# Hybrid retention/conformer trunk layer: the two LayerNorm column means are moved later in the job list

### What does this kernel compute?

```python
h = rms_norm(x, n1_pre) * (1 + sc1) + sh1
q, k, v, g_ret, u_a, u_b, gate_ret, gate_conv = split(h @ w_in)
o = head_group_norm(bidirectional_retention(q, k, v, ...), gn_w)   # (o - mean) * rsqrt(var + eps) * w per head
ret_out = (silu(g_ret) * o) @ ret_w_out
u = depthwise_conv(u_a * sigmoid(u_b), cdw_w, cdw_b)               # width 31
u = silu(layer_norm(u, cln_w, cln_b))                              # mean and variance over the 1024 channels
conv_out = u @ conv_w_out
mixed = sigmoid(gate_ret) * ret_out + sigmoid(gate_conv) * conv_out
x = x + g1 * rms_norm(mixed @ w_mix_out, n1_post)
# then the ConvFFN: up-projection, conv of width 3, SwiGLU, down-projection, norm
```

### What does the change do?

The two LayerNorm jobs leave the loop over the heads. `ln_mean` goes between gate products 4 and 5, `ln_var` between 6 and 7. Nothing is added or removed, but banks 4 to 7 are dealt out anew from `gn_var 1` on.

```diff
         JOBS += [("gn_var", _h - 2)]
     if _h >= 1:
         JOBS += [("gn_mean", _h - 1)]
-    if _h >= 2:
-        JOBS += [(("ln_mean", "ln_var")[_h - 2], 0)]
 JOBS += [("gate_ret", 2), ("gate_conv", 2), ("gn_var", 2), ("gn_mean", 3), ("gate_ret", 3), ("gate_conv", 3), ("gn_var", 3)]
-JOBS += [(_kind, _k) for _k in range(4, KT) for _kind in ("gate_ret", "gate_conv")]
+for _k in range(4, KT):
+    if _k in (5, 7):
+        JOBS += [(("ln_mean", "ln_var")[_k // 7], 0)]
+    JOBS += [("gate_ret", _k), ("gate_conv", _k)]
 JOBS += [("ret_out", _k) for _k in range(KT)]
```

### What did one profiled run look like?

The page is one execution under the profiler, slowest core; times in us unless marked ns, Lnnn a source line. Parts: engine busy times, 40 slices in busy tenths (PEclk is TensorE's granted clock), DMA queues, the critical chain, the costliest instruction groups (busy, mean ns, idle before and its releaser), DMA issues.

```text
span 598.1 us, 9476 instructions; the slowest of 8 cores (589.7 to 598.1 us)
## 1 busy us (share of the span) xinstructions
PE 537.6 (90%) x3686; PEld 511.2 (85%) x3686; DVE 364.3 (61%) x856; ACT 188.5 (32%) x413; POOL 50.9 (9%) x63
## 2 busy tenths in 40 slices
PE   0079999999998999999999968999989999999992
PEld 0068797888887999999999968999979999999992
DVE  3677688788898569998899663013474444442002
ACT  7558823112121242242321246130333332332010
POOL 0020032304123010000000000000021000000002
PEclk9999999999999999999999987999998999999996
DMA  8997644456743946736348752797776777877741
GB/s 235 319 282 231 251 110 154 144 190 211 245 159 115 291 150 225 237 93 247 145 170 290 249 168 90 247 307 267 225 247 204 255 255 258 256 256 264 258 175 42
DMA packets 37934, 127.42 MB, mean 213 GB/s; under 512 B 3917, under 2 KB 8013, under 8 KB 37761
## 3 DMA queue, kind: packets, MB, share of 16 engines
q1 hardware_dynamic: 34673, 124.09, 63.1%
q10 hardware_dynamic: 3216, 2.71, 1.4%
HBM read 124.09 MB, written 2.70 MB: 212 GB/s over the span
## 4 chain that ended last, share of the span: by engine, by line
PE 72%; DVE 14%; DMA 7%; ACT 3%; SPq 2%; issue 1%; POOL 0%; POOLq 0%; DVEq 0%; ACTq 0%
PE ps L430 70%; DMA W<-chunks 7%; DVE acc L1061 3%; PE ps L473 1%; DVE K L1131 1%; SPq L420 1%; DVE K L1111 1%; DVE t L1109 1%; DVE t L1110 1%; DVE acc L1058 1%; SPq L415 1%; ACT conv_y L872 1%; DVE M L1144 0%; DVE gn_v L1256 0%; DVE m_tmp L1143 0%
## 5 line engine op out<-in xcount | busy, mean ns | idle before, releaser
L430 PE MATMUL ps<-hO,W 128*128 128x150 f32 (+1 forms) x768 | 113.0, 310 | 8.0 <-ACT sig_r L819 5.7
L430 PEld LDWEIGHTS ps<-hO,W 128*128 128x128 f32 x768 | 111.4, 198 | 8.5 <-ACT sig_r L819 5.9
L430 PEld LDWEIGHTS ps<-m,W 128*128 128x128 f32 x832 | 108.3, 191 | 4.8 <-issue 3.2
L430 PE MATMUL ps<-m,W 128*128 128x150 f32 x832 | 109.3, 293 | 2.7 <-POOL m L1000 2.0
L1198 DVE SCALAR_TENSOR_TENSOR conv_y<-u,vec,conv_y 128x150 f32<-128x150 f32 x240 | 70.1, 370 | 0.0
L1061 DVE SCALAR_TENSOR_TENSOR acc<-W,cs,acc 128x256 f32<-128x256 f32 x160 | 66.8, 491 | 0.0
L430 PEld LDWEIGHTS ps<-ones,acc 128*128 128x128 f32 x128 | 17.8, 208 | 36.1 <-DVE acc L1061 35.5
L430 PE MATMUL ps<-ones,acc 128*128 128x1 f32 x128 | 17.3, 256 | 33.9 <-DVE acc L1061 33.9
L1371 DVE SCALAR_TENSOR_TENSOR cv<-ps,vec,cv 128x148 f32<-128x148 f32 x44 | 16.4, 372 | 49.8 <-ACT cv L914 49.8
L430 PE MATMUL ps<-g,W 128*128 128x148 f32 x352 | 44.5, 289 | 0.0
L430 PEld LDWEIGHTS ps<-g,W 128*128 128x128 f32 x352 | 44.4, 190 | 0.0
(11 more groups left out here) (195 smaller groups left out, 731.4 us busy)
## 6 DMA issues: line engine op xcount, KB each, us to landing
W<-chunks SPq DMA_DIRECT2D x222, 512.0 KB, 4.9
x_all<-x_seq SPq DMA_DIRECT2D x8, 512.0 KB, 12.8
out_state<-st_sb ACTq DMA_DIRECT2D x8, 256.0 KB, 3.7
tab<-tab SPq DMA_DIRECT2D x1, 1821.0 KB, 12.5
xO<-x_mid ACTq DMA_DIRECT2D x1, 600.0 KB, 10.7
x_own<-x_own SPq DMA_DIRECT2D x1, 512.0 KB, 5.4
out_y<-y SPq DMA_DIRECT2D x1, 370.0 KB, 4.1
vec<-vec SPq DMA_DIRECT2D x1, 276.0 KB, 3.0
```

The costliest lines, as they stand in the source:

```text
L430: mm = lambda out, l, r_, start, stop: pe.matmul(out, l, r_, start=start, stop=stop)
```

### What were the times without the change?

| | |
|---|---|
| time, median of 3 | 599.86 us (598.66 to 619.46) |
| the profiled execution | 599.94 us; span of its slowest core 598.1 us (8 cores: 589.7 to 598.1) |
| PE / PEld busy | 537.6 us (90%) / 511.2 us (85%) |
| DVE / ACT / POOL busy | 364.3 (61%) / 188.5 (32%) / 50.9 (9%) |
| chain that ended last | PE 72%, DVE 14%, DMA 7%, ACT 3% |
| mean granted TensorE clock | 0.978 on the slowest core |

### Did it help?

The kernel now needs 1.5% less time.

| | before | after |
|---|---|---|
| time, median | 599.86 us (as above) | 590.12 us (589.64 to 592.34, 4 runs) |
| ratio | | 0.9852, 95% interval 0.9837 to 0.9868 |
| span of the slowest core (all 8) | 598.1 us (589.7 to 598.1) | 587.8 us (581.6 to 587.8) |
| PE / PEld busy | 537.6 / 511.2 us | 533.7 / 505.5 us |
| ACT busy, instructions | 188.5 us, 413 | 190.5 us, 415 |

The change makes the kernel 1.5% faster, which is 8.9 us of 599.86. It was forecast to take 592 us.

A forecast was written before the change was run, and what follows sets the result against it. The prediction took TensorE as the limit where the change acts: up to 12.3 us from old waits and slow clock, less 3.6 us new waits and 1 us slow clock, gives 7.7 us; 592 us expected, 8 in 10 between 588 and 597.5 us.

The forecast's parts named there:

- both old waits: TensorE's waits of 2.39 us at ln_var and 5.66 us at gate_ret 3; the move takes both away, 8.05 us.
- the wait is ScalarE's order: At gate_ret 3, 5.66 us: its bank waits for gate_ret 2's sigmoid, behind eight Silus (3.33 us) and a table load (1.28 us).
- The new waits: Group norms of heads 2 and 3: 0.5, 0.7, 1.3 us; ret_out 2 and 3's banks: about 1.1 us; 3.6 us given back.
- The slow clock: Granted clock 0.82 around the old waits; the move removes most of the 4.3 us lost, keeping 1 us.
- The 4.3 us of slow matmuls: Two gate jobs take 5.94 us, the next two 6.82 us, four 8.51 us at full clock: some 1.7 and 2.6 us lost.
- The sum: Whole kernel: 12.3 us of waits and slow clock, less 3.6 us new waits and 1 us slow clock, gives 7.7 us.
- the call: Whole kernel: faster by over 2% 0.1, within 2% 0.87, slower by over 2% 0.03.
- the way to end slower: Several short waits keep the clock low for all twelve gate products, adding about 25 us of matmul time, ending near 615 us.

### Why the forecast came near, and which steps were off

**The main cause.** In the kernel before, ScalarE ran the eight LayerNorm Silus (3.33 us), and waited for VectorE before them, ahead of the sigmoids of gates 2 and of the root of head 2's group norm. TensorE stood idle for 5.65 to 7.33 us at gate 3 behind that block. The change puts the block behind almost all gate products. With only the Silus moved, behind the sigmoids of all gates, and list and PSUM banks untouched, the stage from gn_var 1 to mix_out fell from 72.4 us (mean of the cores) to 65.5 us; the full change reaches 64.1 us. So 6.8 of 8.3 us come with ScalarE's order alone. Moving the two jobs and putting the Silus behind all sigmoids as well was not run. In the measured time the change gave 0.9852 of before (interval 0.9837 to 0.9868), 8.9 us.

**That both old waits go** was right. The 2.39 us at ln_var and the 5.66 us at gate_ret 3 behind the Silus, 8.05 us in all, are gone; gate_ret 3 keeps a short wait of 0.48 us behind another sigmoid, which is counted with the new ones below.

**That the wait is ScalarE's order and not a shortage of banks** was argued from the releaser and is now shown. With gates 3 in free banks the wait did not go; it appeared at gn_var 3 as 6.88 to 8.55 us and the stage became 1.5 us longer, since head 2's root was held by the same Silus.

**The new waits** were forecast at 0.5, 0.7, 1.3 and 1.1 us, 3.6 us together. TensorE's matmuls show 0.21, 0.48, 0.96 and 1.08 us, 2.73 us together, each at the place forecast. The forecast counted the old waits by the matmuls too, so this term was 0.9 us too large. By the weight loads, which stand idle a little longer at each restart, the new waits are 0.44, 0.71, 1.19 and 1.31 us, 3.65 us; but by them the old ones are 8.50 us and not 8.05 us.

**The slow clock** is the step of the sum that failed, by its size. The forecast kept 1 us of slow clock after the change; there is none. The granted clock is 1.00 from 346 to 386 us and gates 2 and 3 take 4.3 and 4.4 us on all eight cores. Without that allowance the forecast's own sum is 8.05 + 4.3 - 3.6 = 8.75 us, where 8.9 us was measured. That it comes so close is partly luck: the 0.9 us by which the new waits were put too high about equal what the sum left out (see the balance below). Of the difference between 592 us and the measured 590.12 us this is 1 us; the rest is not larger than the spread of runs (589.64 to 592.34 us).

**What the clock is worth alone** had been read too simply, in the forecast as in my expectation of the run that filled the waits with matmuls. The 4.3 us of slow matmuls are a gain only together with the waits. Before, gate_ret 3 starts 15.5 us behind gn_var 1 on every core, whether gate pair 2 ran at full clock (4.29 us, then a wait of 7.31 us) or not (5.94 + 5.66 us), for the wait ends when ScalarE is done. The first case is core 7 (timeline), the second is core 4, shown ahead of the forecast.

```profile
342.76 4.29 PE L430 MATMUL ps<-hO,W 128*128 128x150 f32 x32
354.87 5.79 PE L430 MATMUL ps<-hO,W 128*128 128x150 f32 x32 [7.31 <-ACT sig_r L819]
```

With matmuls of no use put into both waits (0.35 and 1.19 us of them were left) the clock stayed at 1.00, gates 3 fell from 5.79 to 7.31 us to 4.40 us, and the stage gained 0.8 us on average, as 0.96 us came back as a wait at gn_var 3.

**ln_mean's move** did not appear in the forecast as a term, for TensorE never waited at it in its old place. With ln_mean left there and ln_var moved, TensorE waits 2.60 us at gn_var 2 instead of 0.21 us and the stage is 2.4 us longer than after the full change: ln_mean's square on ScalarE (1.20 us) and its sums on VectorE stood ahead of head 1's root. The forecast never priced this; its end value did not need it, since it added up the waits of the full change.

**The sum and the call.** The sum said 7.7 us, 1.3%, and most of the chance lay on a change within 2%, which the measured 1.5% is. That wording hides that the sum already said a gain: the measured one is more than nine times the half-width of its interval, so it is small but real. What was feared as the way to end slower, a clock kept low by several short waits, did not occur: after the four short waits of the changed kernel the matmuls ran at full clock on all cores.

**The stage's balance** closes to within a microsecond. On the slowest cores (4 before, 0 after) waits and clock give 8.05 + 4.2 - 2.73 = 9.5 us and the stage from gn_var 1 to mix_out 72.65 - 64.07 = 8.58 us. Of the 0.9 us between, 0.26 us is ln_mean's matmul, which now lies inside the stage, and about 0.5 us is the weight loads' extra idle time (3.65 - 2.73 us at four restarts, less 0.45 us at the two of before); some 0.2 us I did not resolve.

**A rule that points the other way.** ScalarE now has 415 instructions instead of 413, two of them more table loads, as Silu and square root fall between sigmoids. The Trainium skill, "ScalarE: Activation LUTs", section "Table sets: the hidden batching unit", advises to batch activations by table set; by that alone the kernel should be slower. It is not, though ScalarE's busy time rose from 188.5 to 190.5 us. The loads are not free: in the trace after, one of 1.28 us runs right ahead of each of the two sigmoids that end the waits of 0.48 and 1.08 us. But what counted more was which work stood in ScalarE's queue ahead of the sigmoids and roots that TensorE waits for.

### What carries over to other kernels?

When a wait names a buffer or a bank, ask what stands ahead of its releaser in that engine's own order, and move that; with only the bank changed here the same wait came back one job pair later, and longer. Count slow-clock matmuls as a gain only where no wait behind them ends at another engine's time. A job whose own wait is nil can still hold up others through the parts that it brings to the other engines, so cost a move by all its parts.

### What did the runs show of the hardware?

- The same idle time did not always go with slow matmuls behind it. After the 2.38 or 2.39 us wait at ln_var the next gate pair took 5.5 to 6.0 us on four of eight cores and 4.3 us on the other four, in one execution of the kernel before; on core 4, one of the slow ones, the granted clock reads 0.50, its lower level, from 350 to 353 us. After waits of 5.65 to 7.33 us the next pair was slow on all eight, and on core 4 the clock read 0.50 from 360 us, inside the wait, to 366 us. Over eight cores of the kernel after, with waits of 0.21 to 1.09 us, none was.
- A switch of ScalarE's table cost 1.28 us and no more. In the kernel before, the last Silu ends at 359.98 us, the load runs from 360.00 us for 1.28 us and the sigmoid starts at 361.29 us. The Trainium skill, "ScalarE: Activation LUTs", section "What ACT_TABLE_LOAD costs", gives about 1283 ns for the load, with which the trace agrees, and a further 1380 ns of drain at each switch, which does not show here; the measurement decides.
